# Prompt attention on one core: where two tiles' mixed values are put, and when the first sample keys are turned

**Profiler page.** How to read it: one execution, slowest core, us unless ns; L and a number is a source line. 1 busy time by engine, 2 the same in 40 slices (tenths; PEclk the granted TensorE clock), 3 DMA queues, 4 the chain that set the end, 5 groups by cost and what they waited for, 6 DMA issues and landing times.

```text
span 1658.8 us, 21602 instructions
## 1 busy us (share of the span) xinstructions
PE 1434.2 (86%) x8337; PEld 1174.5 (71%) x8337; DVE 1107.8 (67%) x1361; ACT 702.6 (42%) x632; POOL 261.1 (16%) x331
## 2 busy tenths in 40 slices
PE   7999999899599999997999958998995899999950
PEld 5786788767477777774489946887674778777730
DVE  3526661447598888884469995714565988888926
ACT  3423022322477667771131213314323777767711
POOL 1110110002012111213100002200021112222216
PEclk9999999999799999999989988999997999999985
DMA  8610164333589999997653001742425899999963
GB/s 326 240 54 1 59 229 177 140 115 130 199 320 350 344 347 345 364 351 259 186 166 102 26 1 40 255 179 86 169 102 196 311 346 348 341 340 358 353 238 111
DMA packets 107121, 356.72 MB, mean 215 GB/s; under 512 B 12521, under 2 KB 42249, under 8 KB 90129
## 3 DMA queue, kind: packets, MB, share of 16 engines
q1 hardware_dynamic: 86784, 308.43, 51.4%
q0 software_dynamic: 16704, 43.44, 7.2%
q10 hardware_dynamic: 3553, 3.73, 0.7%
HBM read 343.33 MB, written 28.72 MB: 224 GB/s over the span
## 4 chain that ended last, share of the span: by engine, by line
PE 40%; DVE 25%; DMA 17%; issue 8%; ACT 6%; POOL 2%; ACTq 0%; DVEq 0%; SPq 0%; POOLq 0%
PE ps L671 15%; DMA raw<-in_w_gate_dram 12%; DVE wlo L1977 9%; PE ps L700 7%; ACT whi L1542 3%; PE ps L1240 3%; DVE xlo L1748 3%; PE ps L719 2%; PE ps L1116 2%; DVE wlo L1745 2%; PE ps L925 2%; DVE arena L2272 2%; PE ps L972 2%; PE ps L950 2%; DVE gb L2272 2%
## 5 line engine op out<-in xcount | busy, mean ns | idle before, releaser
L1977 DVE TENSOR_TENSOR wlo<-raw,whi 128x2048 fp32r<-128x2048 f32 x192 | 435.6, 2285 | 88.6 <-ACT whi L1542 88.4
L1542 ACT ACTIVATE whi<-raw 128x2048 fp32r<-128x2048 f32 x192 | 366.8, 1916 | 158.1 <-DMA raw<-in_w_down_dram 105.7
L1116 PE MATMUL ps<-whi,xhi 128*128 128x512 f32 x768 | 291.7, 407 | 37.3 <-issue 17.5
L1116 PE MATMUL ps<-wlo,xhi 128*128 128x512 f32 x768 | 285.2, 398 | 0.0
L1116 PE MATMUL ps<-whi,xlo 128*128 128x512 f32 x768 | 284.8, 398 | 0.0
L1116 PEld LDWEIGHTS ps<-whi,xhi 128*128 128x128 f32 x768 | 144.0, 191 | 75.5 <-issue 45.6
L1116 PEld LDWEIGHTS ps<-wlo,xhi 128*128 128x128 f32 x768 | 146.6, 191 | 34.8
L1116 PEld LDWEIGHTS ps<-whi,xlo 128*128 128x128 f32 x768 | 146.7, 191 | 32.8
L1748 DVE TENSOR_TENSOR xlo<-ps,xhi 128x1024 fp32r<-128x1024 f32 (+2 forms) x108 | 107.2, 994 | 72.1 <-ACT xhi L1371 34.5
L1745 DVE TENSOR_TENSOR wlo<-raw,whi 128x2048 fp32r<-128x2048 f32 x48 | 108.5, 2285 | 64.9 <-ACT whi L1366 64.9
L671 PE MATMUL ps<-whi,xhi 128*128 128x512 f32 (+1 forms) x400 | 130.0, 407 | 10.1 <-DVE wlo L1745 6.2
(11 more groups left out here) (337 smaller groups left out, 2071.6 us busy)
## 6 DMA issues: line engine op xcount, KB each, us to landing
raw<-in_w_gate_dram SPq DMA_DIRECT2D x66, 1024.0 KB, 8.7
raw<-in_w_up_dram SPq DMA_DIRECT2D x66, 1024.0 KB, 7.5
raw<-in_w_down_dram SPq DMA_DIRECT2D x64, 1024.0 KB, 7.4
raw<-in_w_k_dram SPq DMA_DIRECT2D x8, 1024.0 KB, 7.5
raw<-in_w_v_dram SPq DMA_DIRECT2D x8, 1024.0 KB, 10.0
raw<-in_w_q_dram SPq DMA_DIRECT2D x8, 1024.0 KB, 8.7
whi_rows<-in_cache_mem_k_dram SPq DMA_DIRECT2D x8, 1024.0 KB, 5.1
raw<-in_w_o_dram SPq DMA_DIRECT2D x8, 1024.0 KB, 5.5
```

The costliest lines, as they stand in the source:

```text
L1116: mm = pe.matmul(ps[:, bank + half, :], x[:, k, :], w[s][:, at:at + 512], start=(k == 0 and n == 0), stop=(k == 2 * k_unit - 1 and n == 2))
L1542: act.activation(whi[s % RING][:, :], raw[r % RING][:, :], ACT.Copy).then_inc(sig("hi_made"), 1)
L1977: dve.tensor_tensor(wlo[s % RING][:, :], raw[r % RING][:, :], whi[s % RING][:, :].bitcast(F32), ALU.subtract).then_inc(sig("lo_made"), 1)
```

**Old kernel.**

- time, median of 3 runs: 1661.51 us (1661.15 to 1665.81)
- profiled execution, its own time: 1660.55 us
- its span, from the first to the last instruction: 1658.8 us, mean granted TensorE clock 0.946
- busy share of the span: TensorE matmul 86%, VectorE 67%, ScalarE 42%, GpSimd 16%
- clearing of `p_only` on VectorE (128x2048), once a layer: 1.76 us
- VectorE's idle time before most of its key copies: 1.67 us
- TensorE's load of the count at the experts' end: 0.31 and 0.49 us

**Task.**

```python
def mem_attend(x, k, v, w_q, w_o):
    q = jnp.einsum('ntd,de->nte', x, w_q).reshape(n, t, MEM_HEADS, MEM_HEAD_DIM)
    s = jnp.einsum('nthc,nmhc->nhtm', q, k).astype(jnp.float32) * (MEM_HEAD_DIM ** -0.5)
    p = jax.nn.softmax(s, axis=-1).astype(x.dtype)
    o = jnp.einsum('nhtm,nmhc->nthc', p, v).reshape(n, t, D_MODEL)
    return jnp.einsum('nte,ed->ntd', o, w_o)
...
for l in range(DEPTH):                                  # DEPTH = 2
    hp = layer_norm(DN_ALPHA * hp + mp, ln_g[l, 0], ln_b[l, 0])
    kp, vp = mem_project(mem_prompt, w_k[l]), mem_project(mem_prompt, w_v[l])
    hp = layer_norm(DN_ALPHA * hp + mem_attend(hp, kp, vp, w_q[l], w_o[l]), ln_g[l, 1], ln_b[l, 1])
    hs = layer_norm(DN_ALPHA * hs + mem_attend(hs, cache_mem_k[l], cache_mem_v[l], w_q[l], w_o[l]), ln_g[l, 1], ln_b[l, 1])
    hp = layer_norm(DN_ALPHA * hp + hier_moe(hp, *moe_w), ln_g[l, 2], ln_b[l, 2])
    hs = layer_norm(DN_ALPHA * hs + hier_moe(hs, *moe_w), ln_g[l, 2], ln_b[l, 2])
```

**Patch.** Mixed values of tiles 0 and 1 stay in pair D; those of tile 2 go to pair A and those of tile 3 to pair B. TensorE no longer waits for the low halves of tiles 1 and 2 before the mixed values of tiles 2 and 3, nor for that of tile 3 before it turns the first sample's keys. VectorE clears `p_only` in the middle of the key copies instead of ahead of them. On TensorE the load of the count is put before the last product of the experts, and the waits on the last expert's results go inside the branch and, for the other path, behind it.

```diff
+        MIXED_PAIR = (D_, D_, A_, B_)
...
 mixed_values, TensorE:
-                    else:
-                        pe.wait_ge(sig(f"att{l}_lo"), past(f"att{l}_lo") + t)
-                    pair = pair_chunks(D_)
+                    elif t == 1:
+                        pe.wait_ge(sig(f"att{l}_lo"), past(f"att{l}_lo") + 1)
+                    pair = pair_chunks(MIXED_PAIR[t])
...
-                pe.wait_ge(sig(f"att{l}_lo"), past(f"att{l}_lo") + LASTT)
+                pe.wait_ge(sig(f"pt{l}_copied"), past(f"pt{l}_copied") + LASTT)
+                pe.wait_ge(sig(f"att{l}_lo"), past(f"att{l}_lo") + 2)
                 key_columns(("ks", l, 0), 1)
...
                         pe.wait_ge(sig(f"prob{l}_norm"), past(f"prob{l}_norm") + LASTT)
+                        pe.wait_ge(sig(f"att{l}_lo"), past(f"att{l}_lo") + 3)
...
                 pe.wait_ge(sig(f"att{l}_hi"), past(f"att{l}_hi") + LASTT)
+                pe.wait_ge(sig(f"att{l}_lo"), past(f"att{l}_lo") + LASTT)
                 row_product(f"o{l}", 0, P, cols(0), B_, f"wo{l}", True, False)
...
 experts and further, TensorE:
+                n = further_blocks(pe, l)
                 step(EXPERTS, 0)
-
-            def further(l):
-                pe.wait_ge(sig(f"hid{l}"), past(f"hid{l}") + EXPERTS)
-                pe.wait_ge(sig(f"hid{l}_lo"), past(f"hid{l}_lo") + EXPERTS)
-                pe.wait_ge(sig(f"ye{l}"), past(f"ye{l}") + EXPERTS)
-                n = further_blocks(pe, l)
+                return n
+
+            def further(l, n):
                 def one_block(i):
+                    if isinstance(i, int):
+                        pe.wait_ge(sig(f"hid{l}"), past(f"hid{l}") + EXPERTS)
+                        pe.wait_ge(sig(f"hid{l}_lo"), past(f"hid{l}_lo") + EXPERTS)
+                        pe.wait_ge(sig(f"ye{l}"), past(f"ye{l}") + EXPERTS)
...
 combine_columns, TensorE:
                 pe.wait_ge(sig(f"hid{l}_lo"), past(f"hid{l}_lo") + EXPERTS)
+                pe.wait_ge(sig(f"hid{l}"), past(f"hid{l}") + EXPERTS)
+                pe.wait_ge(sig(f"ye{l}"), past(f"ye{l}") + EXPERTS)
...
 attention, VectorE (ScalarE's high half reads MIXED_PAIR[t] likewise):
-                    lo_of(xlo[:, :, cols(t)], pair_chunks(D_), xhi[:, :, cols(t)]).then_inc(sig(f"att{l}_lo"), 1)
+                    lo_of(xlo[:, :, cols(t)], pair_chunks(MIXED_PAIR[t]), xhi[:, :, cols(t)]).then_inc(sig(f"att{l}_lo"), 1)
...
-                link(dve.memset(p_only, 0.0))
                 for b in range(NB):
                     key_copy(l, b + 1)
+                    if b == NB // 2:
+                        link(dve.memset(p_only, 0.0))
```

More of the change, by code:

```diff
@@ L1346, in _ @@
                 router(l)
-                experts(l)
-                further(l)
+                further(l, experts(l))
                 combine_columns(l)
@@ L1526, in attention @@
                         act.wait_ge(sig("plain_used"), PLAIN[("v", l)] + 1)
-                    act.activation(xhi[:, :, cols(t)], pair_chunks(D_), ACT.Copy).then_inc(sig(f"att{l}_hi"), 1)
+                    act.activation(xhi[:, :, cols(t)], pair_chunks(MIXED_PAIR[t]), ACT.Copy).then_inc(sig(f"att{l}_hi"), 1)
                 for b in range(NB):
```

**After the run.** Run time went down by 1.0%.

| | before | changed |
|---|---|---|
| first measurement, median | 1661.81 us (7 runs) | 1645.97 us (7 runs) |
| ratio, 95% interval | | 0.9896 (0.9861 to 0.993) |
| timed again on one chip, median | 1661.11 us (27 runs) | 1647.28 us (6 runs) |
| ratio, 95% interval | | 0.992 (0.9899 to 0.9941) |
| profiled execution, its own time | 1660.55 us | 1652.69 us |

One of the changed kernel's first seven runs took 6699.17 us, counts as slow, and stands outside the ratio.

What follows compares the result with a forecast made beforehand. It took a chain passing between TensorE, ScalarE and VectorE, not one engine's throughput, to set the end. Terms 5.5 + 2.3 + 1.0 = 8.8 us took 1661.5 to 1652.7 us; likeliest 1653 us, range 1650 to 1657.5 us.

Steps and rivals of the forecast that it cites:

- The step that failed: End of layer 0's experts: count load fits the 2.20 us wait ahead of the last product, branches run without the wait; 2.3 us.
- 41.47 us of TensorE work follow: End of layer 0's experts: all of the 2.3 us counts, as this TensorE work follows on the chain.
- Layer 1's end: End of layer 1's experts: only the count load goes, about 1 us of 2.23 us idle time.
- The attention: Both layers' attention, up to the second sample's keys: 2.75 us gained a layer, 5.5 us in both.
- the waits of tiles 2 and 3: Attention, mixed values: the copy of the turned probabilities becomes the releaser; 0.35 us for each tile, 0.7 us together.
- the first keys: Attention, turning of the first sample's keys: the 2.4 us wait after another low half goes.
- the second keys wait for VectorE: Attention: VectorE's last low half and first key copy, 1.2 us each, pace the second keys' second half, turned at about 1151.65.
- the clearing: Attention, VectorE: the 1.76 us clearing moves into 1.67 us of idle time and should cost nothing.
- The feared other side: Last product's issue delayed 3 us a layer, DMA queue conflicts give back attention's 5.5 us: about 1665 us; slower 0.03.

**Why the prediction was wrong: right in direction, too small a gain.**

**The main cause.** More than half of the gain (7.2 of 13.4 us, as the traces show it stage by stage), and most of what the forecast missed, comes from the three waits on the last expert's results, taken from in front of TensorE's branches: 6.2 us at the end of layer 0's experts, where 2.3 us had been forecast, and 1.0 us in layer 1. With the two edits at the experts' end alone the kernel took 1653.69 against 1661.11 us (7.5 us less, interval 3.7 to 11.3); with the waits moved and the load of the count left after the product it took 1652.73 against 1662.65 us (10.3 us less, 8.0 to 12.5); with the load moved and the waits left it took 1662.27 against 1661.11 us (no gain).

**The step that failed.** The forecast said of layer 0 that the load fits into a wait ahead of the last product and that "the branches then run without the wait: I count 2.3 us". That leaves 3.7 us of the 5.98 us of idle time, about what the two branches took before (0.36 and 3.12 us): it placed the branches behind the product. TensorE's sequencer did not stand there: it had issued the matmuls ahead of their execution, and what had held it before were the waits. In the changed kernel it reached the branches (0.36 and 3.16 us) some 4.5 us before the product ended and was done with them before the result was there; the idle time fell by 4.6 us, from 5.98 to 1.37 us, and the copy of the result that the next work needs ends at 756.94, 0.3 us before that work starts. The Trainium skill, "Advanced Engine Details and Errata", section "Engine Queue Depths", gives TensorE's queue 64 entries. The traces show the sequencer ahead by less: it came to the first branch with 17 of the product's 24 matmuls and 16 weight loads still to start, 33 instructions, and so no run here shows the 64.

**A term that was missing.** The forecast had no clock in it. Before, TensorE was idle for 5.98 us, its granted clock fell to 0.50 (1.2 GHz), and the 16 transposes behind it took 3.65 us; after 1.37 us of idle time they took 1.94 us at 1.00. With 48 useless transposes put into the same idle time of the kernel before, they took 1.94 us as well. That is 1.7 us more, of which 1.6 us reached the matmuls behind them, so layer 0's end is worth 4.6 + 1.6 = 6.2 us where 2.3 us had been counted. That all of it passes on, because 41.47 us of TensorE work follow without a gap, was right.

**The other terms.** Layer 1's end was forecast at 1.0 us, for the load alone, and gave 0.96 us of idle time; the size was right and the reason only in part, for with the load moved alone 0.67 us went, and with the waits moved alone all 0.96 us. The attention was forecast at 2.75 us a layer: the waits of tiles 2 and 3 gave 0.43 and 0.40 us instead of 0.35 each, the first keys 2.51 us, and 0.28 us went back where the second keys wait for VectorE, together 3.1 us. That the clearing would cost nothing was right. In layer 0 the two traces show 4.0 us at this place, but of the three experiments without the attention's edits two gain 0.7 and 0.9 us on the first trace there too, and the third nothing. By time, the attention alone gave 4.2 us (1.3 to 7.0), in which the forecast's 5.5 us and twice 3.1 us both lie.

**The sum.** 2 x 3.1 + 6.2 + 1.0 = 13.4 us. The second measurement of the whole change gave 13.3 us (9.8 to 16.8), the first 17.3 us (11.6 to 23.1). The pair of profiled executions shows 8.0 us only because of what differs between executions: the changed kernel's was 2.1 us late before the first changed instruction, lost 1.4 us to the clock in layer 0's last product (the run with the attention's edits alone and the one with the load alone lost 1.6 us there, the second trace of the whole change lost nothing, so it does not belong to the change), lost 1.5 us between layer 0's experts and layer 1's attention, where the second trace of the whole change lost 0.1, and lost about 2.3 us in layer 1's experts, while some 2 us came back elsewhere. The second trace of the whole change, also 2.0 us late at its start, is 12.2 us shorter than that of the kernel before.

**The feared other side** was that the moved load and branches hold up the last product and that the earlier key loop meets the loads in the DMA queues. Neither showed: with both edits at the experts' end alone layer 0's last product kept its place behind the work ahead of it and ran as before (both within 0.2 us), and the attention's local gain reached the value products in full.

What stays open is how the first measurement's 17.3 us came out above 13.4 (its interval holds that sum), and how the run with the waits moved alone came to 10.3 us (8.0 to 12.5), where its trace shows 6.2 + 1.0 = 7.2 us of local gain. No run tells whether that is chance.

**What to carry to other kernels.**

A wait on the last result in front of branches makes the sequencer serial with the engine; the same wait behind them lets the branches run under matmuls that are already issued. How much hides there has a limit: with the two edits at the experts' end alone, branches of 0.36 and 4.92 us still fitted to within 0.1 us, since the sequencer came to them 4.3 us ahead of the product's end and the copy of the result took another 1.0 us. When idle time of TensorE is priced, the work behind it has to be priced at the clock that the rows show after such an idle time, not only the gap. And when two profiled executions differ less than the medians, count the shift stretch by stretch: a difference that is there before the first changed instruction is not what the change did.

**What the runs showed of the hardware that was not expected.**

One skipped block costs TensorE's sequencer very different times. In layer 0 the second branch took from 3.12 to 4.92 us in seven traces, those of the kernel before, of the changed kernel (twice) and of four experiments; with 48 transposes ahead of it, it took 0.33 us. In layer 1 the same branch took 0.22 to 0.23 us in those seven traces, and 0.34 us in the one with the transposes. The Trainium skill, "Advanced Engine Details and Errata", section "Control Flow Timing", states about 108 ns for a compare-and-branch; the rows of this branch are all above it, while the branch ahead of it took 0.08 us in layer 1. Why the long ones are long was not tried. Rows of the run of the experts' end alone and of the one with the filled idle time:

```profile
L1211 PEldq COMPARE_BRANCH  x2: 223/2570/4916, 756.5 to 1597.8; - x2
```

```profile
L1212 PEldq COMPARE_BRANCH  x2: 332/336/339, 763.2 to 1606.5; - x2
```

How far TensorE's sequencer ran ahead was the same wherever no wait held it: in four traces (the changed kernel twice, the experts' end alone, the waits alone), in both layers, it came to the first instruction behind the last product with 17 matmuls and 16 weight loads still to start.

TensorE's clock after a short idle time also varied between executions of the same instructions: before the last product, 2.2 us of idle time were followed by full clock in the kernel before, and 2.58 us in the changed kernel by matmul pairs of 1.05 instead of 0.62 us. The length of the idle time alone does not tell it: 1.94 us were followed by pairs of 0.62 us with the waits moved alone, and from the third pair on by pairs of 0.97 to 1.05 us in the run with the transposes.
